# Retention stage: the spreading of a head's values waits for the masked scores of the head ahead, chunk states come ahead of the group variance, scores two steps later

## The edit

The spread of head r gets one more wait: for the masked scores of head r-1 (`v_sm` counts two per head). On VectorE the variance of head h-2 moves behind the chunk states of head h-1. On TensorE the scores move from step 3 to step 5 of the query projection, the transposed keys from 9 to 10, and the transposed outputs from 12 to 13.

```diff
@@ pe_program
-                proj(s, c, hT, tbs, BANKS_A, 0, 3)
+                proj(s, c, hT, tbs, BANKS_A, 0, 5)
                 if h == 0:
                     prev_transposes(7)
                 else:
                     scores(h - 1)
-                proj(s, c, hT, tbs, BANKS_A, 3, 9)
+                proj(s, c, hT, tbs, BANKS_A, 5, 10)
                 if h == 0:
                     perm(15, TB, BANKS_B)
                 if h < H and h > 0:
                     keys_to_tokens(h)
-                proj(s, c, hT, tbs, BANKS_A, 9, 12)
+                proj(s, c, hT, tbs, BANKS_A, 10, 13)
                 if h == 0:
                     prev_state(7)
                     keys_to_tokens(0)
                 if h >= 2:
                     outputs_to_features(h - 2, 3, 4)
-                proj(s, c, hT, tbs, BANKS_A, 12, KC).then_inc(S["p_q" if h < H else "p_cv"], 1)
+                proj(s, c, hT, tbs, BANKS_A, 13, KC).then_inc(S["p_q" if h < H else "p_cv"], 1)
@@ dve_program
-                if h >= 2:
-                    group_var(h - 2)
                 if h >= 1:
                     chunk_states(h - 1)
                 if h >= 2:
+                    group_var(h - 2)
                     group_scale(h - 2)
                 if h >= 1:
                     scores(h - 1)
@@ pool_program
             def spread_values(r):
+                w.wait_ge("v_sm", 2 * r)
                 w.wait_ge("d_tabr", 16)
                 w.wait_ge("a_vt", len(VALUES))
                 w.wait_ge("p_su", 4 * r)
```

## The computation

```python
def step(s, inp):                     # one chunk of 128 tokens
    qc, kc, vc = inp
    scores = jnp.einsum('blhd,bmhd->bhlm', qc, kc) * dmask[None]
    inner = jnp.einsum('bhlm,bmhd->blhd', scores, vc)
    cross = jnp.einsum('blhd,bhde->blhe', qc, s) * q_dec[None, :, :, None]
    s_new = s * chunk_dec[None, :, None, None] + jnp.einsum(
        'blhd,blhe->bhde', kc * k_dec[None, :, :, None], vc)
    return s_new, inner + cross
...
mu = jnp.mean(o, axis=-1, keepdims=True)
var = jnp.mean(jnp.square(o - mu), axis=-1, keepdims=True)
on = ((o - mu) * lax.rsqrt(var + GN_EPS)).reshape(B, T, R) * gn_g
ret_out = silu(g) * on
```

## Where the time went without the edit

| | before |
|---|---|
| median of the runs | 2553.8 us |
| the profiled execution's own time | 2556.3 us |
| its span (core 0, the slowest) | 2554.8 us |
| spans of the cores | 2527.0 to 2554.8 us |
| TensorE busy | 2276.7 us (89%) |
| VectorE busy | 806.1 us (32%) |
| ScalarE busy | 457.5 us (18%) |
| GpSimd busy | 138.6 us (5%) |
| granted TensorE clock, core 0 | 0.964 of full speed |
| chain of work that ended last | TensorE 82%, DMA 9%, VectorE 4%, issue 3% |

### Its profile

How to read it: one execution, slowest core, us unless ns; L and a number is a source line. 1 busy time by engine, 2 the same in 40 slices (tenths; PEclk the granted TensorE clock), 3 DMA queues, 4 the chain that set the end, 5 groups by cost and what they waited for, 6 DMA issues and landing times.

```text
span 2554.8 us, 33936 instructions; the slowest of 8 cores (2527.0 to 2554.8 us)
## 1 busy us (share of the span) xinstructions
PE 2276.7 (89%) x13769; PEld 1145.5 (45%) x13769; DVE 806.1 (32%) x1314; ACT 457.5 (18%) x861; POOL 138.6 (5%) x214
## 2 busy tenths in 40 slices
PE   3989988899998698996899999999989999999994
PEld 2544545455554244553445443443434435344342
DVE  1334555641222124111124224133142331422407
ACT  2541125541111122322122000000000000000003
POOL 0000021100001000011100000000000000000000
PEclk9999999999999899998999999999999999999997
DMA  7434144446657633679953333224233232333323
GB/s 184 149 98 70 34 114 125 135 122 122 124 110 123 166 66 58 116 130 162 171 91 67 69 64 66 54 46 83 50 67 66 45 72 50 66 66 63 56 59 154
DMA packets 43964, 238.40 MB, mean 93 GB/s; under 512 B 5572, under 2 KB 9252, under 8 KB 21540
## 3 DMA queue, kind: packets, MB, share of 16 engines
q0 software_dynamic: 28800, 174.14, 38.2%
q1 hardware_dynamic: 15012, 62.09, 6.9%
HBM read 389.75 MB, written 20.59 MB: 161 GB/s over the span
## 4 chain that ended last, share of the span: by engine, by line
PE 82%; DMA 9%; DVE 4%; issue 3%; ACT 1%; POOL 0%; DVEq 0%; SPq 0%; ACTq 0%; POOLq 0%
PE PS L355 47%; PE PS L791 15%; PE PS L610 8%; PE PS L389 4%; DMA SL<-ck 2%; DMA SL<-w_v 2%; DMA RX<-xp 1%; PE PS L553 1%; PE PS L346 1%; DMA SL<-w_cg 1%; DMA scs<-RX 1%; DVE RX L1458 1%; DMA SL<-cv 1%; PE PS L693 1%; DVE RA L1229 1%
## 5 line engine op out<-in xcount | busy, mean ns | idle before, releaser
L355 PE MATMUL PS<-RH,SL 128*128 128x512 bf16 x6480 | 1095.2, 329 | 12.9 <-DMA SL<-w_cg 9.7
L355 PEld LDWEIGHTS PS<-RH,SL 128*128 128x128 bf16 x6480 | 553.1, 98 | 537.8 <-issue 32.3
L791 PE MATMUL PS<-SL,RA 128*128 128x512 bf16 x1584 | 381.6, 384 | 64.0 <-DVE RX L1458 29.9
L1458 DVE TENSOR_TENSOR RX<-RX,PS 128x512 f32<-128x512 f32 x396 | 272.4, 688 | 163.7 <-PE PS L791 163.5
L791 PEld LDWEIGHTS PS<-SL,RA 128*128 128x128 bf16 x1584 | 135.3, 98 | 308.5 <-issue 198.5
L1467 DVE TENSOR_TENSOR RA<-RA,PS 128x512 bf16<-128x512 f32 x132 | 65.2, 549 | 632.6 <-PE PS L355 632.6
L1118 ACT ACTIVATE RA<-PS 128x512 f32<-128x512 f32 x132 | 55.3, 492 | 1034.7 <-PE PS L355 1034.7
L355 PE MATMUL PS<-RA,SL 128*128 128x512 bf16 (+1 forms) x976 | 183.2, 346 | 9.2 <-DMA SL<-w_k 4.7
L610 PE MATMUL PS<-SL,RA 128*128 128x512 bf16 x576 | 130.3, 388 | 31.3 <-DVE RX L1349 22.6
L828 ACT ACTIVATE RX<-PS 128x512 bf16<-128x512 f32 (+7 forms) x130 | 77.4, 621 | 377.1 <-PE PS L355 178.5
L355 PEld LDWEIGHTS PS<-RA,SL 128*128 128x128 bf16 x976 | 86.5, 99 | 97.5 <-issue 17.2
(11 more groups left out here) (177 smaller groups left out, 1360.9 us busy)
## 6 DMA issues: line engine op xcount, KB each, us to landing
SL<-w_gate POOLq DMA_DIRECT2D x22, 1024.0 KB, 8.1
SL<-w_up POOLq DMA_DIRECT2D x22, 1024.0 KB, 12.3
SL<-w_down POOLq DMA_DIRECT2D x22, 1024.0 KB, 10.9
RX<-xp SPq DMA_DIRECT2D x16, 1024.0 KB, 7.0
SL<-ck POOLq DMA_DIRECT2D x28, 512.0 KB, 10.6
SL<-cv POOLq DMA_DIRECT2D x28, 512.0 KB, 10.1
RX<-xprev SPq DMA_DIRECT2D x8, 1024.0 KB, 14.3
MKV<-sret SPq DMA_DIRECT2D x16, 512.0 KB, 4.5
```

The lines of the kernel that those rows point to most:

```text
L355: ins = e.matmul(psf(b, m), s[:, kc, 128 * c:128 * c + 128], src[:, kc, t0:t0 + m], start=kc == 0, stop=kc == KC - 1)
L791: ins = e.matmul(psf(b), hid[:, g % 2, k_, 128 * t:128 * t + 128], s[:, k_, co:co + 512], start=k_ == 0, stop=k_ == 3)
L1458: e.tensor_tensor(out=xres[:, t, 512 * cb:512 * cb + 512], in0=xres[:, t, 512 * cb:512 * cb + 512], in1=psf(b), op=ALU.add).then_inc(S["v_ ...
```

## Measured

The edit saved 0.63% of the run time.

The changed kernel took 2540.34 us against 2556.5 us (medians): the ratio is 0.9937, with a 95% interval of 0.9917 to 0.9956. Of 2556.5 us that is a gain of 11 to 21 us, 16.1 us at the middle; 11.5 us had been predicted. The median of the kernel before stood at 2553.8 us ahead of the prediction; two more executions moved it to 2556.5. Some executions of every kernel fall into a slower state, in which cores are granted a lower clock, and ratios compare the others alone.

The account below looks back on a forecast made before the run. TensorE was taken to bound the retention loop, its scores waiting 24.1 us for VectorE's chunk states; less 11 us of new waits and 1.5 us left, about 11.5 us would be saved: 2542 us, range 2533 to 2552.

Parts of the forecast that it names:

- the sum: Retention loop: 24.1 us of waits before the scores, less 11 us of new waits and 1.5 us left, saves about 11.5 us.
- What is taken away: TensorE in the retention loop: the scores' wait for VectorE's chunk states, 24.1 us in eight iterations, is nearly all lost.
- What comes back: Transposed keys wait for late masks, about 1.6 us in six iterations, transposed outputs as much in the last: 11 us.
- the old wait: TensorE's wait before the scores for the chunk states, 24.1 us in eight iterations, of which 1.5 us would be left.
- the iterations with the overlap: Where GpSimd's spread runs beside the rotary addition, as in iteration 5: 3.08 us against 1.35 us without a spread, 1.7 us.
- the moved variance: VectorE, iteration 5: without the variance ahead of the last state updates, an estimated 0.9 us less.
- the later steps: TensorE: two steps of the projection put 1.05 us of other matmuls ahead of the scores.
- The way to end slower: Masks so late that keys and outputs wait 3 us each in seven iterations: 42 us for 24, or 2572 us.

## Looking back

### Why the prediction was right, and where it was short

It forecast a small gain, 2542 us in a range of 2533 to 2552, and 2540.34 us was measured: the direction and the range were right. The saving was put at 11.5 us and came to some 16 (a ratio of 0.9937, 0.9917 to 0.9956). That the time still came within 2 us is in part luck: the forecast was taken from a median of 2553.8 us for the kernel before, which later stood at 2556.5, and the waits gave less than forecast while a term that the sum did not have, the clock, gave about 7 us.

- **What is taken away: right.** It said that TensorE's wait for the chunk states ahead of the scores, 24.1 us in eight iterations, would all but vanish. It went to 1.7 us. The rotary addition (VectorE's sum that ends the rotation of a head's queries, ahead of the chunk states) fell from 3.08 to 1.35 us where GpSimd's spread had run beside it. One condition was not seen: the scores also need a third bank, which ScalarE's gate activation releases. After the change that came last, 0.2 us behind the chunk states, so by these times still earlier states alone would hardly have brought the scores further.
- **What comes back: right in kind, a little small in size.** It said that the variance behind the states would make the masks late, by way of the square root's table load (1.28 us), with the masks done 4.8 us behind the states, and that the transposed keys would wait 1.6 us in six iterations and the transposed outputs as much in the last. The masks were done 5.0 us behind the states, the keys waited 10.3 us in six iterations, the outputs 2.4 us. With 1.7 us of the old wait left that is 14.4 us, where 12.5 had been forecast. With the variance put back ahead of the states the keys waited 0.2 us, and the kernel took 2532.68 us, less than with the whole change.
- **The term that was missing: TensorE's clock.** The sum counted waits only, and called the 24.1 us of them the most that the change could take away. Before the change TensorE ran at about half of its clock for some 3.3 us behind many of the waits (six of eight on one core), so that the same 18 matmuls took 4.78 in place of 3.11 us. With repeated matmuls in place of most of the standstill, and the order else unchanged, the granted clock of the loop went from 0.95 to 1.00, and the time from the first scores to the last from a mean of 177.7 to 170.1 us, though more was computed: 7.6 us of clock. On the four cores whose clock no longer fell, the changed kernel took 161.5 us for it. So shorter waits gave 170.1 - 161.5 = 8.6 us and the clock 7.6; on the other four cores the clock still fell once, behind a wait of the keys of 2.0 us, which leaves the mean at 162.3 us and the gain of the loop at 15.4 us. By the rows, the waits between first and last scores fell from 21.3 to 11.8 us, 9.5 us; the 0.9 us between that and 8.6 is not explained. The Trainium skill (TensorE: Matmul & The Clock Gate, "HAM oscillation — how this bites in real kernels") describes matmuls that start at half speed behind waits for DMA; the trace agrees on the speed, here behind waits for VectorE, with 4.78 against 3.11 us.
- **Which part carries it: the place of the spread, for more than had been said.** The prediction gave it 1.7 us in the iterations with the overlap, four of eight. With that part alone the waits fell by 6.7 us, as that says, but the kernel took 2542.94 us and the loop lost 10.4 us: the rest goes with the clock, 0.98 in the loop in place of 0.95 to 0.97. With that part taken out of the change the kernel took 2555.1 and 2555.5 us, as long as before. Without it a spread also fell on the moved variance and held one of its additions for 1.70 in place of 0.17 us, which made the keys wait up to 3.3 us.
- **The two other parts: they work against each other.** The prediction counted 1.05 us an iteration for the later steps and 0.9 us for the moved variance, as if they added up. With the spread in its new place, the later steps took 8.8 us off the loop where the variance stayed ahead of the states, and 3.1 us where it was moved. The moved variance took 1.9 us off at the old steps, and added 3.8 us at the later ones, where its late masks hold up the keys.
- **The way to end slower did not come.** It needed keys and outputs to wait 3 us each in seven iterations; with the whole change the longest wait of the keys was 2.0 us.

The main cause of the outcome: GpSimd's spread no longer runs beside VectorE's operations that TensorE waits for, which shortens those waits, and the shorter waits keep TensorE's clock up. That part alone took 10.4 us off the loop, the whole change 15.4 us. Filling the waits that the changed kernel still has was not tried.

### What to carry to other kernels

Before moving work on the engine that is waited for, see what a second engine runs beside it: here an off-path operation of 3.6 us lengthened the operations on the path, and one wait on a semaphore that put it elsewhere brought most of the gain. When a wait of TensorE is to be shortened, count the matmuls behind it as well as the wait, by comparing the same group behind a long and behind a short wait. An operation moved out of one chain lands in another: follow what waits for it (here a root, its table load, the masks and the banks that they free). Measure parts of a change in pairs as well as one by one: here the fastest kernel was the change without one of its three parts, 2532.68 against 2540.34 us.

### What the runs showed of the hardware

- GpSimd's spread reads SBUF, and VectorE's operations with two inputs in SBUF that met it lasted longer: the rotary addition 3.08 in place of 1.35 us, an addition of nine columns 1.70 in place of 0.17 us, the one ending 1.21 us behind the spread, the other with it, as if they had been held until then. With one input in PSUM they ran on: two operations that add to the sample states (line 1260) took 1.27 us beside the spread, at 451.65, and 1.28 us ahead of it. The Trainium skill (SBUF — State Buffer, "Who interferes with whom") says that an operation of VectorE with two SBUF inputs contends with a GpSimd instruction that reads SBUF; the trace agrees, for a large operation and for a tiny one.
- The clock fell behind a wait of 2.26 us in one iteration, and not behind one of the same length in the next; on one core of the kernel before it did not fall behind a wait of 3.98 us, behind which it fell on the seven others. What decides between them these runs do not show.
- Repeated matmuls in place of a wait did not lengthen the loop and gave clock back: 7.6 us of a loop of 177.7 us.
